# Summing the squares of a norm on VectorE, with one ones-matmul per sub-tile

## The chip, the cores and the metric

The kernel runs on all 8 cores of one Trainium2 chip, each on its own eighth of the frames, with no exchange between the cores. The metric is the device time of the slowest core in microseconds. One execution was also taken by the profiler; all rows below are of its slowest core, core 2. Engines: PE is TensorE's matmuls (PEld its weight loads), DVE is VectorE, ACT is ScalarE, POOL is GpSimd, SP is SyncE.

## The reference

A two-layer trunk over 16384 prompt frames and 8 x 32 sample frames of width 2048. Layer 0 mixes frames with a gated short convolution, layer 1 with causal pooling; each layer also has an MLP of width 8192. What the change touches is the norm, which stands before each mixer and each MLP and at the end:

```python
def rmsnorm(x, g):
    xf = x.astype(jnp.float32)
    r = lax.rsqrt(jnp.mean(xf * xf, axis=-1, keepdims=True) + EPS)
    return (xf * r).astype(x.dtype) * g

def sqrelu_mlp(z, w1, w2):
    h = jax.nn.relu(jnp.einsum('bld,df->blf', z, w1))
    return jnp.einsum('blf,fd->bld', h * h, w2)

def trunk(x, ...):
    for i in range(DEPTH):
        z = rmsnorm(x, mix_norm[i])
        y, st = ...                  # short_conv_mixer for i = 0, pool_mixer for i = 1
        x = x + y
        x = x + sqrelu_mlp(rmsnorm(x, ffn_norm[i]), ffn_w1[i], ffn_w2[i])
    return rmsnorm(x, final_norm), ...
```

## The kernel before

A core works through its frames in two passes of T = 1066 columns. x is held in SBUF with the width on the partitions: 16 chunks (KC) of 128 rows, each 1066 columns of fp32. The columns are cut into three sub-tiles of 356, 355 and 355 (`subs`). A pass is: load and transpose x; norm 0; convolution mixer; norm 2; MLP; norm 1; pool mixer; norm 3; MLP; norm 4; transpose and store. So there are five norms in a pass, ten in all. Norms 0, 2 and 3 (mode "z") write the scaled bf16 copy z that the matmuls read; norm 1 (mode "stats") writes only the reciprocals in rbuf, which the pool mixer applies itself on full rows; norm 4 (mode "final") scales x in place.

The mean over the width is a sum over 16 chunks and over 128 partitions. Per sub-tile ScalarE squares the 16 chunks into bf16 buffers `sq` (three of them, used in turn), and for each TensorE multiplies by a 128 x 128 matrix of ones, adding up in one PSUM bank, so that every partition gets the whole sum. ScalarE takes the square root into `rs` (a single buffer), VectorE the reciprocal into rbuf (line 337), and then VectorE scales the 16 chunks (`stt`, line 266). The line of every matmul is 271, of every ScalarE operation 254, of every `tt` on VectorE 262, since helpers issue them: go by the tiles.

The order on each engine is the order in which the program is written; nothing is rescheduled. `Sched` keeps one counter per engine and gives each instruction the waits that its operands need. TensorE skips waits on itself; VectorE and ScalarE do wait for their own earlier results:

```python
for k, v in d.items():
    if eng == "pe" and k == "e_pe":
        continue
```

So in a norm VectorE's queue holds, sub-tile by sub-tile, what the function writes for it, and TensorE's queue holds the ones-matmuls of all three sub-tiles before the first product of the next stage. Such a product (`w1_group`, `mixer_conv`) runs through the three sub-tiles in turn, with 16 matmuls each that need all chunks of z of that sub-tile. Weights come in slabs by DMA from GpSimd's queue into four buffers.

Of the kernel before, what the change touches and what calls it, by code (L numbers as in the profile page):

```python
# [6 lines left out]
F32 = mybir.dt.float32  # L7
BF16 = mybir.dt.bfloat16
AF = mybir.ActivationFunctionType
ALU = mybir.AluOpType  # L10
# [143 lines left out]
def build_program(cfg):  # L154
    c = cfg
    D, DFF, KC, HC, HG, NG, PGC, T = c.D, c.DFF, c.KC, c.HC, c.HG, c.NG, c.PGC, c.T
# [4 lines left out]
    def dram(name, shape, kind="ExternalInput"):  # L161
        return nc.dram_tensor(name, shape, F32, kind=kind).ap()
# [10 lines left out]
    out = dram("out", [c.NOUT, D], kind="ExternalOutput")  # L173

    with ExitStack() as es:
        def sb(name, shape, dt):
            return es.enter_context(nc.sbuf_tensor(name, shape, dt))
# [6 lines left out]
        mixb = [work[:, i * c.MW:(i + 1) * c.MW] for i in range(6)]  # L184
        stage = [work[:, i * D:(i + 1) * D] for i in range(c.NST)]
        rbuf = sb("rbuf", [128, T], F32)
        NSQ = 3
        SUBW = max(n for _, n in subs)
        sq = [sb(f"sq{i}", [128, SUBW], BF16) for i in range(NSQ)]
        NRT = 2  # L190
        rtb = [sb(f"rt{i}", [128, SUBW], F32) for i in range(NRT)]
        rs = sb("rs", [128, SUBW], F32)
        cv_sb = sb("cv_sb", [128, NVEC * KC], F32)
        ident = sb("ident_sb", [128, 128], F32)
        ones = sb("ones", [128, 128], BF16)
# [7 lines left out]
        ps = es.enter_context(nc.psum_tensor("ps", [128, 8, 512], F32))  # L203

        S = Sched(nc, es)
# [13 lines left out]
        RB = [Res(f"rb{s}") for s in range(NSUB)]  # L219
        SQ = [Res(f"sq{i}") for i in range(NSQ)]  # L220
        RT = [Res(f"rt{i}") for i in range(NRT)]
        RS = Res("rs")
        BANK = [Res(f"bank{i}") for i in range(8)]
        CONST = Res("const")
        TAB = Res("tab")
# [7 lines left out]
        def next_bank():  # L233
            b = state["bank"]
            state["bank"] = (b + 1) % 8
            return b

        def alt_eng():
            state["alt"] ^= 1
            return "act" if state["alt"] else "dve"  # L240
# [4 lines left out]
        def gv(i, m):  # L245
            return cv_sb[:, i * KC + m:i * KC + m + 1]

        def act_fn(out_, in_, func, scale=None, bias=None):
            kw = {}
            if scale is not None:  # L250
                kw["scale"] = scale
            if bias is not None:
                kw["bias"] = bias
            return lambda e: e.activation(out=out_, in_=in_, func=func, **kw)  # L254

        def copy_op(eng, out_, in_, reads, writes):
            if eng == "act":
                return S.op("act", act_fn(out_, in_, AF.Copy), reads, writes)
            return S.op("dve", lambda e: e.tensor_copy(out=out_, in_=in_), reads, writes)  # L259

        def tt(out_, in0, in1, op, reads, writes):
            return S.op("dve", lambda e: e.tensor_tensor(out=out_, in0=in0, in1=in1, op=op),  # L262
                        reads, writes)

        def stt(out_, in0, scalar, in1, op0, op1, reads, writes):
            return S.op("dve", lambda e: e.scalar_tensor_tensor(out=out_, in0=in0, scalar=scalar,  # L266
                                                               in1=in1, op0=op0, op1=op1),
                        reads, writes)

        def mm_fn(out_, lhsT, rhs, start, stop):  # L270
            return lambda e: e.matmul(out_, lhsT, rhs, start=start, stop=stop)  # L271
# [19 lines left out]
        for g, w in enumerate(WINDOWS):  # L291
            S.op("dve", (lambda g, w: lambda e: e.tensor_scalar(
                out=tab[:, g, :], in0=posv[:, :], scalar1=float(w), scalar2=None, op0=ALU.min))(g, w),
# [3 lines left out]
        def load_pass(p):  # L297
            for c0 in range(0, T, 128):
# [8 lines left out]
                for m4 in range(NQ4):  # L307
# [3 lines left out]
                                 ident[:n, :n]) for q in range(4)]  # L311
                    S.op("pe", fns, reads=STAGE[b] + STX[b] + [CONST], writes=[BANK[bank]])
                    src = ps[:, bank, :].rearrange("p (q c) -> p q c", q=4)[:, :, :n]
                    dst = x[:, 4 * m4:4 * m4 + 4, c0:c0 + n]
                    copy_op(alt_eng(), dst, src, [BANK[bank]],
                            [X[4 * m4 + q][s] for q in range(4) for s in ss])
# [8 lines left out]
        def norm(vec_idx, mode):  # L325
            for s, (c0, n) in enumerate(subs):
                bank = next_bank()
                for m in range(KC):
                    qi = state["sq"]
                    state["sq"] = (qi + 1) % NSQ  # L330
                    S.op("act", act_fn(sq[qi][:, :n], x[:, m, c0:c0 + n], AF.Square),
                         [X[m][s]], [SQ[qi]])
                    S.op("pe", mm_fn(ps[:, bank, :n], ones[:, :], sq[qi][:, :n], m == 0, m == KC - 1),
                         [SQ[qi], CONST], [BANK[bank]])
                S.op("act", act_fn(rs[:, :n], ps[:, bank, :n], AF.Sqrt, scale=1.0 / D, bias=EPS),
                     [BANK[bank]], [RS])
                S.op("dve", (lambda c0, n: lambda e: e.reciprocal(out=rbuf[:, c0:c0 + n], in_=rs[:, :n]))(c0, n),  # L337
                     [RS], [RB[s]])
                if mode == "stats":
                    continue  # L340
                for m in range(KC):
                    if mode == "z":
                        stt(z[:, m, c0:c0 + n], x[:, m, c0:c0 + n], gv(vec_idx, m), rbuf[:, c0:c0 + n],
                            ALU.mult, ALU.mult, [X[m][s], RB[s], CONST], [Z[m][s]])
                    else:
                        stt(x[:, m, c0:c0 + n], x[:, m, c0:c0 + n], gv(vec_idx, m), rbuf[:, c0:c0 + n],
                            ALU.mult, ALU.mult, [X[m][s], RB[s], CONST], [X[m][s]])

        def mixer_conv(p):
            csb, ub, cvb = mixb[0:2], mixb[2:4], mixb[4:6]  # L350
            CSB, UB, CVB = MIX[0:2], MIX[2:4], MIX[4:6]
            for mp in range(KC // 2):
                for kind in (1, 2, 0):
# [3 lines left out]
                    for j in range(2):  # L357
                        m = 2 * mp + j
                        for s, (c0, n) in enumerate(subs):
                            bank = next_bank()  # L360
                            fns = [mm_fn(ps[:, bank, :n], view[:, k, j * 128:(j + 1) * 128],
                                         z[:, k, c0:c0 + n], k == 0, k == KC - 1) for k in range(KC)]
                            S.op("pe", fns, [SR] + [Z[k][s] for k in range(KC)], [BANK[bank]])
                            if kind == 1:
                                copy_op("act", csb[j][:, c0:c0 + n], ps[:, bank, :n], [BANK[bank]], [CSB[j]])
                            elif kind == 2:
# [156 lines left out]
        for p in range(2):  # L523
            load_pass(p)
            norm(0, "z")
            mixer_conv(p)
            norm(2, "z")
            ffn(0)
            norm(1, "stats")
            mixer_pool(p)  # L530
            norm(3, "z")
            ffn(1)
            norm(4, "final")
            store_pass(p)
# [62 lines left out]
def run(cfg, inputs):  # L597
    key = (cfg.D, cfg.DFF, cfg.NPC, cfg.NS, cfg.T)
    if key not in _NC_CACHE:
        _NC_CACHE[key] = build_program(cfg)  # L600
    nc = _NC_CACHE[key]
    inputs = {k: np.ascontiguousarray(np.asarray(v, dtype=np.float32)) for k, v in inputs.items()}
    in_maps = [host_inputs(cfg, core, **inputs) for core in range(cfg.ncores)]
    res = run_bass_kernel_spmd(nc, in_maps, core_ids=list(range(cfg.ncores)))
    outs = [r["out"] for r in res.results]
    c = cfg
    n = c.ncores
    y_prompt = np.concatenate([o[0:c.NPC] for o in outs], axis=0)[None]
    y_sample = np.stack([o[c.NPC:c.NPC + c.NS] for o in outs], axis=0)
    b = c.NPC + c.NS  # L610
    conv_p = outs[n - 1][b:b + 2][None, None]
    conv_s = np.stack([o[b + 2:b + 4] for o in outs], axis=0)[None]
    pool_p = outs[n - 1][b + 4:b + 19][None, None]
    pool_s = np.stack([o[b + 19:b + 34] for o in outs], axis=0)[None]
    return (np.ascontiguousarray(y_prompt), np.ascontiguousarray(y_sample), np.ascontiguousarray(conv_p),
            np.ascontiguousarray(pool_p), np.ascontiguousarray(conv_s), np.ascontiguousarray(pool_s))
# [4 lines left out]
```

How the kernel before makes its waits and increments, by code:

```python
    def replay(self, eng, e):  # L143
        for waits, fns, key, inc in self.q[eng]:
            for k, v in waits:
                e.wait_ge(self.h[k], v)
            n = len(fns)
            for i, fn in enumerate(fns):
                inst = fn(e)
                if i == n - 1 and key is not None:
                    inst.then_inc(self.h[key], inc)
```

## Time and profile before

| | |
|---|---|
| Time of the runs shown | 6378.32 us, median of 2 (6277.77 and 6478.88) |
| Profiled execution | 5507.69 us, span 5505.7 us on core 2 (cores 5498.7 to 5505.7) |
| PE busy | 5023.4 us, 91% |
| DVE busy | 2019.3 us, 37% |
| ACT busy | 704.0 us, 13% |
| Ones-matmuls | 480, 412 ns each by the page |
| Squares on ScalarE | 480, 491 ns each |

The busy times are shares of the profiled span; a matmul's duration contains some of its neighbours', because matmuls are pipelined. The two runs shown were not profiled, and the profiled execution lies below both.

### The profile page before, as it was taken

Reading aid. Unit: us, or ns where it says so; the run is one execution under the profiler, and the core shown is the slowest. Engines: PE = TensorE matmul, PEld = TensorE weight load, DVE = VectorE, ACT = ScalarE, POOL = GpSimd, SP = SyncE. Lnnn points to the kernel's source line nnn. Section 1 sums busy time; section 2 is a strip of 40 time slices with the busy share of each in tenths; the row PEclk is TensorE's granted clock in tenths of the full one; section 3 lists DMA queues with packets and bytes.
Section 4 is the critical chain, followed back from the end, with each engine's and each line's share of the span. In section 5 each row is a group of like instructions: output and inputs, shape, how many; then the busy total and the mean of one; then the engine's idle time right before and its main releaser. Section 6 shows DMA issues by size and latency. Waiting matters only on the chain.

```text
span 5505.7 us, 84271 instructions; the slowest of 8 cores (5498.7 to 5505.7 us)
## 1 busy us (share of the span) xinstructions
PE 5023.4 (91%) x32176; PEld 3199.7 (58%) x32176; DVE 2019.3 (37%) x3462; ACT 704.0 (13%) x1545; POOL 338.0 (6%) x332
## 2 busy tenths in 40 slices
PE   3999999999955999999759998999999479999996
PEld 2666566666633666666536665666666246666664
DVE  3222333333367333333532323333333763333334
ACT  2110211100011111100221102110000121110002
POOL 0000000000000000000000000000000000000000
PEclk7999999999977999999869999999999689999997
DMA  4565455555413555555425554555554045555551
GB/s 95 64 75 71 55 75 73 74 71 76 72 21 39 76 70 77 70 76 71 90 88 72 75 72 54 76 71 73 74 73 70 12 54 71 76 71 76 70 77 64
DMA packets 539266, 380.08 MB, mean 69 GB/s; under 512 B 5991, under 2 KB 534631, under 8 KB 534631
## 3 DMA queue, kind: packets, MB, share of 16 engines
q0 software_dynamic: 533632, 339.76, 47.3%
q1 hardware_dynamic: 5245, 34.93, 1.7%
q8 instruction: 269, 4.41, 0.3%
q14 instruction: 120, 0.98, 0.1%
HBM read 697.09 MB, written 17.32 MB: 130 GB/s over the span
## 4 chain that ended last, share of the span: by engine, by line
PE 87%; DVE 8%; DMA 3%; issue 1%; ACT 0%; DVEq 0%; ACTq 0%; SPq 0%
PE ps L271 86%; DVE z L266 3%; DVE work L262 2%; DMA work<-xin 2%; DMA out<-work 1%; DVE rbuf L337 1%; PE ps L274 1%; DVE x L266 1%; DVE work L266 1%; ACT work L254 0%; DMA posv_sb<-posv 0%; DMA ident_sb<-ident 0%; ACT sq L254 0%; ACT rs L254 0%; DVEq L146 0%
## 5 line engine op out<-in xcount | busy, mean ns | idle before, releaser
L271 PE MATMUL ps<-z,slab 128*128 128x355 bf16 (+1 forms) x17280 | 2656.5, 317 | 255.1 <-DVE x L266 155.8
L271 PEld LDWEIGHTS ps<-z,slab 128*128 128x128 bf16 x17280 | 1702.0, 99 | 1204.5 <-issue 261.0
L271 PE MATMUL ps<-scr,slab 128*128 128x355 bf16 (+1 forms) x13824 | 2094.3, 314 | 0.0
L271 PEld LDWEIGHTS ps<-scr,slab 128*128 128x128 bf16 x13824 | 1350.3, 98 | 739.1
L262 DVE TENSOR_TENSOR x<-ps,x 128x355 f32<-128x355 f32 (+1 forms) x1632 | 862.5, 528 | 1209.8 <-PE ps L271 1208.2
L262 DVE TENSOR_TENSOR scr<-ps,rt 128x355 bf16<-128x355 f32 (+1 forms) x768 | 405.9, 529 | 1461.0 <-ACT rt L254 1461.0
L254 ACT ACTIVATE rt<-ps 128x355 f32<-128x355 f32 (+1 forms) x768 | 358.8, 467 | 2948.6 <-PE ps L271 2948.6
L281 POOL DMA_DIRECT2D slab<-w x256 | 258.5, 1010 | 3789.5 <-PE ps L271 3789.5
L254 ACT ACTIVATE sq<-x 128x355 bf16<-128x355 f32 (+1 forms) x480 | 197.1, 491 | 875.2 <-PE ps L271 437.7
L271 PE MATMUL ps<-sq,ones 128*128 128x355 bf16 (+1 forms) x480 | 176.4, 412 | 39.4 <-ACT sq L254 23.3
L262 DVE TENSOR_TENSOR work<-work,ps 128x355 f32<-128x355 f32 (+1 forms) x96 | 50.3, 524 | 344.4 <-PE ps L271 342.8
L274 PE MATMUL ps<-ident_sb,work 128*128 128x128 f32 (+1 forms) x288 | 56.2, 385 | 122.1 <-DMA work<-xin 122.1
L266 DVE SCALAR_TENSOR_TENSOR z<-x,cv_sb,rbuf 128x355 bf16<-128x355 f32 (+1 forms) x288 | 145.6, 586 | 1.9
L271 PEld LDWEIGHTS ps<-sq,ones 128*128 128x128 bf16 x480 | 48.7, 102 | 165.2 <-issue 163.9
L254 ACT ACTIVATE work<-ps 128x356 f32<-128x356 f32 (+3 forms) x134 | 65.2, 504 | 489.2 <-PE ps L271 393.2
L274 PEld LDWEIGHTS ps<-ident_sb,work 128*128 128x128 f32 (+1 forms) x288 | 52.5, 214 | 125.7 <-issue 125.7
L281 POOL DMA_DIRECT2D slab<-w_in x48 | 55.0, 1147 | 907.4 <-PE ps L271 906.5
L262 DVE TENSOR_TENSOR work<-work 128x1066 f32<-128x1066 f32 x80 | 101.6, 1270 | 8.7 <-DVE work L262 0.5
L266 DVE SCALAR_TENSOR_TENSOR work<-work,cv_sb 128x1066 f32<-128x1066 f32 x64 | 85.1, 1329 | 48.0 <-ACT work L254 22.5
L337 DVE RECIPROCAL rbuf<-rs 128x355 f32<-128x355 f32 (+1 forms) x30 | 71.2, 2374 | 82.5 <-ACT rs L254 82.5
L274 PE MATMUL ps<-ident_sb,x 128*128 128x128 f32 (+3 forms) x288 | 48.2, 344 | 49.1 <-DVE work L259 26.1
L262 DVE TENSOR_TENSOR scr<-ps,work 128x355 bf16<-128x355 f32 (+1 forms) x96 | 49.2, 526 | 111.3 <-PE ps L271 111.3
(30 smaller groups left out, 417.6 us busy)
## 6 DMA issues: line engine op xcount, KB each, us to landing
slab<-w POOLq DMA_DIRECT2D x256, 1024.0 KB, 10.4
slab<-w_in POOLq DMA_DIRECT2D x48, 1024.0 KB, 10.7
work<-xin SPq DMA_DIRECT2D x16, 1024.0 KB
slab<-w_out POOLq DMA_DIRECT2D x16, 1024.0 KB, 9.6
out<-work SPq DMA_DIRECT2D x15, 1024.0 KB
slab<-pool_w POOLq DMA_DIRECT2D x8, 512.0 KB, 5.7
out<-work SPq DMA_DIRECT2D x1, 832.0 KB
work<-xin SPq DMA_DIRECT2D x2, 336.0 KB
```

Source lines behind the costliest of these rows:

```text
L254: return lambda e: e.activation(out=out_, in_=in_, func=func, **kw)
L262: return S.op("dve", lambda e: e.tensor_tensor(out=out_, in0=in0, in1=in1, op=op), reads, writes)
L266: return S.op("dve", lambda e: e.scalar_tensor_tensor(out=out_, in0=in0, scalar=scalar, in1=in1, op0=op0, op1=op1), reads, writes)
L271: return lambda e: e.matmul(out_, lhsT, rhs, start=start, stop=stop)
L274: return lambda e: e.transpose(out_, in_, idn)
L281: S.dma("pool", lambda e: e.dma_start(out=view, in_=src_ap), slab_sem[i], reads=(), writes=[SLABR[i]])
L337: S.op("dve", (lambda c0, n: lambda e: e.reciprocal(out=rbuf[:, c0:c0 + n], in_=rs[:, :n]))(c0, n), [RS], [RB[s]])
```

## The change

The sixteen squares of a sub-tile are no longer sent to TensorE one by one. VectorE turns the first into an fp32 tile `acc`, adds the next fourteen to it, and writes the last sum as bf16 into `accb`; one matmul with the matrix of ones then sums that over the partitions. There are two buffers `sq` in place of three. `acc` and `accb` exist once.

```diff
-        NSQ = 3
+        NSQ = 2
...
+        acc = sb("acc", [128, SUBW], F32)
+        accb = sb("accb", [128, SUBW], BF16)
...
                     S.op("act", act_fn(sq[qi][:, :n], x[:, m, c0:c0 + n], AF.Square),
                          [X[m][s]], [SQ[qi]])
-                    S.op("pe", mm_fn(ps[:, bank, :n], ones[:, :], sq[qi][:, :n], m == 0, m == KC - 1),
-                         [SQ[qi], CONST], [BANK[bank]])
+                    if m == 0:
+                        S.op("dve", (lambda qi, n: lambda e: e.tensor_copy(out=acc[:, :n], in_=sq[qi][:, :n]))(qi, n),
+                             [SQ[qi]], [ACC])
+                    elif m < KC - 1:
+                        tt(acc[:, :n], acc[:, :n], sq[qi][:, :n], ALU.add, [ACC, SQ[qi]], [ACC])
+                    else:
+                        tt(accb[:, :n], acc[:, :n], sq[qi][:, :n], ALU.add, [ACC, SQ[qi]], [ACCB])
+                S.op("pe", mm_fn(ps[:, bank, :n], ones[:, :], accb[:, :n], True, True),
+                     [ACCB, CONST], [BANK[bank]])
```

VectorE in the first norm before the MLP, before the change: the last adds into x of the stage ahead, then reciprocal and scalings, sub-tile after sub-tile. In brackets is what a row waits for: s_pe, s_act, s_dve are the counters of TensorE, ScalarE and VectorE.

```order
L262 TENSOR_TENSOR x<-ps,x 128x356 [waits s_pe]
L262 TENSOR_TENSOR x<-ps,x 128x355 [waits s_pe] x2
L337 RECIPROCAL rbuf<-rs 128x356 [waits s_act]
L266 SCALAR_TENSOR_TENSOR z<-x,cv_sb,rbuf 128x356 [waits s_dve]
L266 SCALAR_TENSOR_TENSOR z<-x,cv_sb,rbuf 128x356 x15
L337 RECIPROCAL rbuf<-rs 128x355 [waits s_act]
```

The same place of VectorE with the change (line numbers are those of the changed file):

```order
L266 TENSOR_TENSOR x<-ps,x 128x356 [waits s_pe]
L266 TENSOR_TENSOR x<-ps,x 128x355 [waits s_pe] x2
L338 CAST acc<-sq 128x356 [waits s_act]
L266 TENSOR_TENSOR acc<-acc,sq 128x356 [waits s_dve,s_act] x14
L266 TENSOR_TENSOR accb<-acc,sq 128x356 [waits s_dve,s_act]
L348 RECIPROCAL rbuf<-rs 128x356 [waits s_act]
L270 SCALAR_TENSOR_TENSOR z<-x,cv_sb,rbuf 128x356 [waits s_dve]
L270 SCALAR_TENSOR_TENSOR z<-x,cv_sb,rbuf 128x356 x15
L338 CAST acc<-sq 128x355 [waits s_act]
L266 TENSOR_TENSOR acc<-acc,sq 128x355 [waits s_dve,s_act] x14
L266 TENSOR_TENSOR accb<-acc,sq 128x355 [waits s_dve,s_act,s_pe]
L348 RECIPROCAL rbuf<-rs 128x355 [waits s_act]
```

A copy and fifteen adds now stand ahead of each reciprocal, those of the second sub-tile behind the scalings of the first.

TensorE in the first norm of the program, at its end and where the next stage begins, before the change (z,slab are the stage's products, d_slab0 a slab's DMA):

```order
L271 MATMUL ps<-sq,ones 128x356 [waits s_act] x16
L271 MATMUL ps<-sq,ones 128x355 [waits s_act,s_dve]
L271 MATMUL ps<-sq,ones 128x355 [waits s_act] x31
L271 MATMUL ps<-z,slab 128x356 [waits d_slab0,s_dve]
L271 MATMUL ps<-z,slab 128x356 x15
L271 MATMUL ps<-z,slab 128x355 [waits s_dve]
```

And with the change:

```order
L275 MATMUL ps<-accb,ones 128x356 [waits s_dve,s_act]
L275 MATMUL ps<-accb,ones 128x355 [waits s_dve]
L275 MATMUL ps<-accb,ones 128x355 [waits s_dve,s_act]
L275 MATMUL ps<-z,slab 128x356 [waits d_slab0]
L275 MATMUL ps<-z,slab 128x356 x15
L275 MATMUL ps<-z,slab 128x355 [waits s_act]
```

The 48 ones-matmuls of the norm are three. The first product no longer waits for VectorE itself, because the third ones-matmul ahead of it already waits for a later point of VectorE's queue.

## Rows read from the trace of the kernel before

**Rows 1.** The page: the chain's shares of the span by engine and by line.
```profile
PE 87%; DVE 8%; DMA 3%; issue 1%; ACT 0%; DVEq 0%; ACTq 0%; SPq 0%
PE ps L271 86%; DVE z L266 3%; DVE work L262 2%; DMA work<-xin 2%; DMA out<-work 1%; DVE rbuf L337 1%; PE ps L274 1%; DVE x L266 1%; DVE work L266 1%; ACT work L254 0%; DMA posv_sb<-posv 0%; DMA ident_sb<-ident 0%; ACT sq L254 0%; ACT rs L254 0%; DVEq L146 0%
```

**Rows 2.** Windows: norm 2, MLP, norm 1, pool mixer's VectorE part.
```profile
core 2: us, PE busy (x) PEld busy (x) DVE busy (x) ACT busy (x) POOL busy (x), PEclk, DMA share, GB/s
...
603.30:641.70 38.40, 25.13 (x83) 8.80 (x81) 31.89 (x53) 20.44 (x50) 1.14 (x1) 0.68 0.24 28
641.70:1567.00 925.30, 925.30 (x6114) 597.99 (x6115) 303.65 (x575) 90.27 (x193) 62.30 (x63) 1.00 0.52 71
1567.00:1591.10 24.10, 16.64 (x48) 4.52 (x45) 7.66 (x4) 19.36 (x48) 0.74 (x1) 0.69 0.14 23
1591.10:1694.60 103.50, 7.37 (x32) 3.90 (x33) 95.85 (x106) 0.00 (x0) 0.00 (x0) 0.53 0.00 0
```

**Rows 3.** Timeline of norm 2: start, length, engine, line, tiles, count, idle before.
```profile
603.59 0.53 DVE L262 TENSOR_TENSOR x<-ps,x 128x355 f32<-128x355 f32 x1 [1.90 <-PE ps L271]
603.73 5.17 ACT L254 ACTIVATE sq<-x 128x356 bf16<-128x356 f32 x13 [98.16 <-PE ps L271]
...
609.46 0.47 ACT L254 ACTIVATE rs<-ps 128x356 f32<-128x356 f32 x1 [0.55 <-PE ps L271]
...
610.03 2.38 DVE L337 RECIPROCAL rbuf<-rs 128x356 f32<-128x356 f32 x1 [5.91 <-ACT rs L254]
...
612.51 8.09 DVE L266 SCALAR_TENSOR_TENSOR z<-x,cv_sb,rbuf 128x356 bf16<-128x356 f32 x16
...
620.52 2.37 DVE L337 RECIPROCAL rbuf<-rs 128x355 f32<-128x355 f32 x1
...
624.53 3.92 PE L271 MATMUL ps<-z,slab 128*128 128x356 bf16 x16
...
630.99 2.37 DVE L337 RECIPROCAL rbuf<-rs 128x355 f32<-128x355 f32 x1
...
631.22 3.96 PE L271 MATMUL ps<-z,slab 128*128 128x355 bf16 x16 [2.77 <-DVE z L266]
633.46 8.09 DVE L266 SCALAR_TENSOR_TENSOR z<-x,cv_sb,rbuf 128x355 bf16<-128x355 f32 x16
...
641.69 8.53 PE L271 MATMUL ps<-z,slab 128*128 128x355 bf16 x47 [6.51 <-DVE z L266]
```

**Rows 4.** Groups by line and shape: busy us, mean ns, idle before.
```profile
L262 DVE TENSOR_TENSOR x<-ps,x 128x355 f32<-128x355 f32 x1088 | 574.7, 528 | 825.3 <-PE ps L271 825.3
...
L254 ACT ACTIVATE sq<-x 128x355 bf16<-128x355 f32 x320 | 130.7, 493 | 0.6 <-ACT sq L254 0.2
...
L262 DVE TENSOR_TENSOR work<-work 128x1066 f32<-128x1066 f32 x80 | 101.6, 1270 | 8.7 <-DVE work L262 0.5
L266 DVE SCALAR_TENSOR_TENSOR z<-x,cv_sb,rbuf 128x355 bf16<-128x355 f32 x192 | 97.0, 587 | 1.2
...
L337 DVE RECIPROCAL rbuf<-rs 128x355 f32<-128x355 f32 x20 | 47.5, 2373 | 21.2 <-ACT rs L254 21.2
...
L337 DVE RECIPROCAL rbuf<-rs 128x356 f32<-128x356 f32 x10 | 23.8, 2378 | 61.4 <-ACT rs L254 61.4
...
L262 DVE TENSOR_TENSOR tmp<-work,tab 128x15 f32<-128x15 f32 x16 | 2.7, 168 | 0.0
...
L322 DVE COPY zh<-x 128x240 f32<-128x240 f32 x1 | 0.3, 281 | 0.0
L320 DVE COPY uh<-x 128x32 f32<-128x32 f32 x1 | 0.2, 183 | 0.1
```

**Rows 5.** Timeline of the pool mixer: four adds, each reading the one before.
```profile
4408.10 5.39 DVE L262 TENSOR_TENSOR work<-work 128x1066 f32<-128x1066 f32 x4
```

**Rows 6.** Windows at the start of the MLP, columns as in rows 2.
```profile
641.70:646.00 4.30, 4.30 (x21) 2.39 (x22) 0.72 (x2) 0.25 (x1) 0.00 (x0) 0.70 0.01 4
646.00:650.00 4.00, 4.00 (x28) 2.62 (x27) 1.06 (x2) 0.69 (x2) 0.00 (x0) 1.00 0.00 0
```

More of the change, by code:

```diff
@@ L222, in build_program @@
         RS = Res("rs")
+        ACC = Res("acc")
+        ACCB = Res("accb")
         BANK = [Res(f"bank{i}") for i in range(8)]
```

## The prediction

> **What bounds the kernel now.** I read the chain of waits first. 87% of the span is TensorE's, nearly all of it the large matmuls of line 271, and VectorE holds 8% [rows 1]. Then the stages: in the long ones TensorE is busy without a hole at a granted clock of 1.00, and a norm is a pause of 24 to 38 us between two of them, in which VectorE (31.89 of 38.4 us) or ScalarE (19.36 of 24.1 us) works and TensorE mostly waits [rows 2]. So what the change is worth is read inside a norm, and TensorE's share of the whole says nothing about it.
>
> The timeline of one norm shows three sub-tiles [rows 3]. For the first, the last add into x ends at 603.59 + 0.53 = 604.12; sixteen squares and sixteen ones-matmuls run as a pair of streams; the square root ends at 609.93, and the reciprocal starts at 610.03. From there VectorE never pauses: reciprocal and sixteen scalings repeat, and the starts of the reciprocals (610.03, 620.52, 630.99) lie 10.48 apart. The squares of sub-tiles two and three are done in ScalarE's and TensorE's time beside it: they cost nothing today. TensorE takes up the next stage with the first sub-tile at 624.53, as soon as its ones-matmuls are through, waits again for each later one, and starts the last third at 641.69, right after the last scaling. In a norm VectorE is the bound, with the statistics of two sub-tiles of three hidden behind it.
>
> The totals are in the table by shape [rows 4]: the ten reciprocals of 356 columns are the first sub-tiles of the ten norms, and VectorE idled 61.4 us before them; the twenty of 355 columns are the others, with 21.2 us, which must lie in the two statistics-only norms, since with scalings between no second or third reciprocal waits [rows 3]. So **82.6 us** is all that statistics cost VectorE's path now, in thirty sub-tiles.
>
> **What the change removes.** 450 of 480 ones-matmuls. They fill a pause of TensorE; where they are on the path (the first sub-tiles, and the statistics-only norms) they are inside the 82.6 us, so removing them is booked there once and nowhere else. Squares and square roots stay in number.
>
> **What it adds.** On VectorE, per sub-tile, one copy that turns bf16 into fp32, then fifteen adds, each of which reads the sum that the add before it wrote and so waits for it; then a path of one matmul, one square root, and only then the reciprocal. All of it stands in VectorE's one queue between the scalings of two sub-tiles, so nothing hides it: of sub-tile two the adds begin when sub-tile one has been scaled, as the order shows. Call the adds C and the way through TensorE and ScalarE R.
>
> *An add.* The kernel has no add of 355 columns from SBUF alone. With one operand in PSUM it takes 528 ns [rows 4]. From SBUF one of 1066 columns takes 1270 ns and one of 15 columns 168 [rows 4], so a column costs 1102 / 1051 = 1.049 ns, and 355 of them 168 + 340 x 1.049 = 525 by estimate. The two agree: 0.527 us.
>
> *The gap between linked adds.* Four linked adds took 5.39 us, so a start follows a start after (5.39 - 1.27) / 3 = 1.373, which is 0.103 over the duration [rows 5]. Unlinked scalings of 355 columns overlap instead: sixteen in 8.09 us, 0.506 each, under their duration of 587 ns [rows 3, 4]. The new adds are linked, so 0.527 + 0.103 = **0.63 us**. Each also waits for its square. A hop from one engine to another is 0.10, as from the square root's end to the reciprocal (609.93 to 610.03). With two square buffers one round is add, hop, square, hop: 0.527 + 0.1 + 0.493 + 0.1 = 1.22 for two steps, 0.61 each, just under 0.63; it does not bind, but barely.
>
> *The copy.* Small copies out of SBUF took 183 ns for 32 columns and 281 for 240 [rows 4], 0.471 ns a column, hence 183 + 323 x 0.471 = 0.335 us; at an add's price 0.527.
>
> C = 0.335 + 15 x 0.63 = **9.8 us**. Ends: 16 x 0.506 = 8.1 if links cost nothing; 16 x (0.527 + 0.2) = 11.6 if each add pays two hops.
>
> *R.* Now the last square of the first sub-tile ends at 603.73 + 5.17 = 608.90, and the reciprocal starts at 610.03: matmul, square root and three hops in 1.13 us [rows 3]. The new path is the same with VectorE at its head: **1.2 us**, between 1.13 and 1.3 (not quite two hops more). VectorE has nothing to do in it, since its next instruction is that reciprocal.
>
> **Sum.** Thirty sub-tiles now put C + R = 11.0 us ahead of their reciprocal, in place of 82.6 in all: 30 x 11.0 - 82.6 = **+247 us**. Eight norms with scaling pay about 27 each (first sub-tile 11.0 - 6.1 = 4.9, then twice 11.0), the two others about 17.
>
> **Who waits behind it.** TensorE's queue holds the three ones-matmuls of a norm ahead of the next stage, so the third, which needs the adds of sub-tile three, now also holds up the products of sub-tiles one and two. These are 32 matmuls, which now take 3.92 and 3.96 us [rows 3], and between that third ones-matmul and the last scaling they have square root, reciprocal and scalings, some 11 us. So they stay covered, with 3 us to spare. The first 4.3 us of the stage now run at a clock of 0.70 with 21 matmuls, the next 4.0 at 1.00 with 28 [rows 6], a loss of about 1.3 us per norm; afterwards TensorE has just worked (better) after a longer rest (worse): 6 x 1.3 = 8 us either way, taken as zero. ScalarE waits for adds with its squares, but nothing else of it is due. The DMA engines are little used in a norm (share 0.24 [rows 2]); SP's stores and loads after the final norm only move with it. In the pool mixer TensorE rests for 103 us in any case [rows 2], so there the +17 is simply passed on.
>
> **Which time.** The profiled execution took 5507.7 us (span 5505.7), so the sum gives 5755 there. The runs shown are 16% longer, 6277.8 and 6478.9, and have no rows of their own. All terms are durations of VectorE, ScalarE and hops, so I add the +247 unchanged to their median 6378.3: **6625 us**, 3.9% slower. If everything stretched with the run it would be +286.
>
> **Rivals.**
> *Links cost nothing.* The adds then follow each other like the scalings, C = 8.1, and 30 x (8.1 + 1.13) - 82.6 = +194: 6572. For it stands only that pitch of unlinked instructions; [rows 5] speaks against it. The Trainium skill, page "VectorE: DVE Perf Modes", section "The DRAIN you can't avoid", has this rule: an instruction waits for the pipe ahead of it to empty in any case, so the semaphore comes free, and one should cut the count of instructions, not of semaphores. By that rule it is this rival; the trace disagrees as to the semaphore (0.103 us a link), while the count, 480 more, speaks against the change either way.
> *Links cost double,* or the two square buffers bind: C = 11.6, R = 1.3, +304: 6682. The margin of 0.02 us above is what speaks for it.
> *VectorE adds at its copy's rate:* 0.335 each with no gap, C = 5.4, +113: 6491, within 2%. Every fp32 add in the trace is slower.
> *Not slower: the pause pays back.* Something makes the runs shown 871 us longer than the profiled execution. If it is TensorE's own load, ten pauses of some 25 us more, in which it does a sixteenth of its ones-matmuls, could make the long stages after them faster. The point from which it decides: 247 of the 871 us, 28%. In the profile the granted clock of the long stages is 1.00 already, and nothing is left to give back there.
> That the change does something else is out: the order has it as written.
>
> **How the numbers follow.** Chances: forecast 0.65, free links 0.12, double links 0.12, copy's rate 0.04, payback 0.07. The range goes from the lower run shown with the copy's rate (6278 + 113) to the upper with double links (6479 + 304) and the 8 us of clock: 6390 to 6790. A difference below 2% is about what this measurement cannot tell from none; the two runs shown differ by 3.2% themselves. Slower by more than 2%: the first three cases, less a little for that scatter, 0.87; within 2%: copy's rate and part of the payback, 0.10; faster 0.03.
>
> **What the changed profile would show.** Span 5700 to 5815; 30 ones-matmuls out of the fp32 sums' bf16 copy; VectorE's busy time up by 30 x 0.335 + 450 x 0.527 = 247 us; adds at 0.52 to 0.53 us that start 0.63 apart; 11 us between the last scaling of a sub-tile and the next reciprocal; the norm of [rows 3] ending at about 668.5 instead of 641.7. I am wrong if adds overlap (start to start under 0.52), if they wait for squares, or if the long stages change their time.

## The result, and the profile after

The change makes the kernel slower: 1.049 times the time of before, 95% interval 1.041 to 1.057. The forecast had the direction right and the size somewhat low (1.039 to 1.045 in its two readings); its time was wrong. It said 6625 us in a range of 6390 to 6790; the median of twelve executions was 6062.9 us, and of ten executions before 5802.5.

One thing is needed to read these numbers: in many executions, before and after alike, the cores of one die or of both run at a lower granted clock and the time is up to 18% longer (the two runs shown ahead of the prediction, 14 and 18% longer, count among them), so from here on only executions at the higher clock are compared, or in runs 1 and 7 a core that ran at it. Those executions lie at 5505.5 to 5508.7 us before and at 5792.1 to 5796.4 after. The profiled executions were 5507.7 us (span 5505.7) and 5792.1 us (span 5790.6): 284.4 us, where the sum had +247.

The page of the changed kernel, whose slowest core is core 6: busy times by engine (us, share of the span, instructions), then the chain of waits by engine and by line.

```profile
span 5790.6 us, 84264 instructions; the slowest of 8 cores (5784.3 to 5790.6 us)
...
PE 4857.8 (84%) x31726; PEld 3154.8 (54%) x31726; DVE 2265.0 (39%) x3942; ACT 744.3 (13%) x1545; POOL 337.4 (6%) x332
...
PE 81%; DVE 12%; DMA 3%; issue 2%; ACT 1%; DVEq 0%; ACTq 0%; SPq 0%
```

TensorE does 450 instructions less and is busy 166 us less, and the kernel is slower. The chain that ended last lost nothing by that: VectorE's share of it rose from 8% [rows 1] to 12%, and VectorE is busy 245.7 us more (2265.0 - 2019.3), which the prediction had at 247.

The timeline of the same norm as [rows 3] (norm 2 of the first pass; start, length, engine, line, tiles, count, idle time before and what ended it):

```profile
635.91 0.53 DVE L266 TENSOR_TENSOR x<-ps,x 128x355 f32<-128x355 f32 x1 [1.90 <-PE ps L275]
636.35 0.34 DVE L338 CAST acc<-sq 128x356 f32<-128x356 bf16 x1
...
637.91 0.53 DVE L266 TENSOR_TENSOR acc<-acc,sq 128x356 f32<-128x356 f32 x1 [0.17 <-DVE acc L266]
638.59 0.50 ACT L258 ACTIVATE sq<-x 128x356 bf16<-128x356 f32 x1 [0.20 <-DVE acc L266]
638.62 0.53 DVE L266 TENSOR_TENSOR acc<-acc,sq 128x356 f32<-128x356 f32 x1 [0.17 <-DVE acc L266]
...
647.04 0.53 DVE L266 TENSOR_TENSOR accb<-acc,sq 128x356 bf16<-128x356 f32 x1 [0.17 <-DVE acc L266]
647.72 0.45 PE L275 MATMUL ps<-accb,ones 128*128 128x356 bf16 x1 [11.92 <-DVE accb L266]
648.27 0.47 ACT L258 ACTIVATE rs<-ps 128x356 f32<-128x356 f32 x1 [1.45 <-PE ps L275]
...
648.84 2.38 DVE L348 RECIPROCAL rbuf<-rs 128x356 f32<-128x356 f32 x1 [1.27 <-ACT rs L258]
651.32 8.09 DVE L270 SCALAR_TENSOR_TENSOR z<-x,cv_sb,rbuf 128x356 bf16<-128x356 f32 x16
659.33 0.33 DVE L338 CAST acc<-sq 128x355 f32<-128x355 bf16 x1
...
671.67 2.38 DVE L348 RECIPROCAL rbuf<-rs 128x355 f32<-128x355 f32 x1 [1.27 <-ACT rs L258]
...
693.48 7.24 PE L275 MATMUL ps<-z,slab 128*128 128x356 bf16 x32
...
705.07 10.19 PE L275 MATMUL ps<-z,slab 128*128 128x355 bf16 x56 [4.35 <-DVE z L270]
```

The reciprocals are no longer 10.48 us apart but 22.83 (648.84 to 671.67): between the last scaling of a sub-tile (659.41) and the next reciprocal lie 12.26 us, the copy, fifteen adds, and 1.27 in which VectorE waits for the lone matmul and the square root. An add lasts 0.53 us and the next starts 0.70 us after the start of this one (637.91 to 638.62), not 0.63. From the last add into x to the last third of the next stage it is 68.6 us (636.44 to 705.07), where it was 37.6. TensorE's products of sub-tiles one and two run in 7.24 us behind the third ones-matmul and then wait 4.35 for the last scaling: they stay covered.

The groups by line and shape that answer to [rows 4] (busy us, mean ns, idle before):

```profile
L266 DVE TENSOR_TENSOR acc<-acc,sq 128x355 f32<-128x355 f32 x280 | 147.9, 528 | 49.6 <-DVE acc L266 45.2 <-DVE acc L338 3.5 <-ACT sq L258 1.0
...
L266 DVE TENSOR_TENSOR acc<-acc,sq 128x356 f32<-128x356 f32 x140 | 74.1, 529 | 26.3 <-DVE acc L266 22.7 <-DVE acc L338 2.4 <-ACT sq L258 1.2
...
L348 DVE RECIPROCAL rbuf<-rs 128x355 f32<-128x355 f32 x20 | 47.5, 2376 | 25.6 <-ACT rs L258 25.6
L348 DVE RECIPROCAL rbuf<-rs 128x356 f32<-128x356 f32 x10 | 23.8, 2378 | 12.9 <-ACT rs L258 12.9
...
L266 DVE TENSOR_TENSOR accb<-acc,sq 128x355 bf16<-128x355 f32 x20 | 10.6, 531 | 4.8 <-DVE acc L266 4.8
...
L266 DVE TENSOR_TENSOR accb<-acc,sq 128x356 bf16<-128x356 f32 x10 | 5.3, 530 | 1.7 <-DVE acc L266 1.7
```

The adds' durations are as forecast. The idle time before them is 49.6 + 26.3 + 4.8 + 1.7 = 82.4 us, 0.183 for each of 450, where the forecast had 0.103. The waits before the thirty reciprocals are 38.5 us, 1.28 each, where it had 1.2. The long stages did not change. The first MLP as the chain of waits has it, before and then with the change (start, length, engine, line):

```profile
641.69 925.35 PE ps L271 x6113
705.07 925.49 PE ps L275 x6112
```

Its granted clock is 1.00 with the change too, as in [rows 2].

### The profile page after: what moved, and what is told of

It is laid out like the page before. It is cut to its first block, busy times and chain, and to the rows that moved or that the text cites. A ratio compares the mean times of both kernels' runs of the same rounds, so it can differ in the third digit from the quotient of the medians.

```text
span 5790.6 us, 84264 instructions; the slowest of 8 cores (5784.3 to 5790.6 us)
## 1 busy us (share of the span) xinstructions
PE 4857.8 (84%) x31726; PEld 3154.8 (54%) x31726; DVE 2265.0 (39%) x3942; ACT 744.3 (13%) x1545; POOL 337.4 (6%) x332
## 4 chain that ended last, share of the span: by engine, by line
PE 81%; DVE 12%; DMA 3%; issue 2%; ACT 1%; DVEq 0%; ACTq 0%; SPq 0%
PE ps L275 80%; DVE acc L266 4%; DVE z L270 3%; DVE work L266 2%; DVE x L270 1%; DMA work<-xin 1%; PE ps L278 1%; DVE rbuf L348 1%; DMA out<-work 1%; DVE work L270 1%; DVEq L146 0%; DVE accb L266 0%; ACT rs L258 0%; ACT work L258 0%; DMA posv_sb<-posv 0%
## 5 line engine op out<-in xcount | busy, mean ns | idle before, releaser
L275 PE MATMUL ps<-accb,ones 128*128 128x355 bf16 (+1 forms) x30 | 13.7, 455 | 532.6 <-DVE accb L266 532.6
L258 ACT ACTIVATE sq<-x 128x355 bf16<-128x355 f32 (+1 forms) x480 | 237.4, 500 | 1141.8 <-DVE acc L338 650.6
L266 DVE TENSOR_TENSOR acc<-acc,sq 128x355 f32<-128x355 f32 (+1 forms) x420 | 222.0, 529 | 75.9 <-DVE acc L266 67.8
L348 DVE RECIPROCAL rbuf<-rs 128x355 f32<-128x355 f32 (+1 forms) x30 | 71.3, 2376 | 38.5 <-ACT rs L258 38.5
```

## The experiments

A measured time is the span of the slowest core in one profiled execution, in runs 1 and 7 that of core 5; the ninth has further executions. The change is the span of 5790.6 us, the kernel before that of 5505.7.

**1. Four square buffers.** What makes a gap of 0.17 us between linked adds: the waits themselves, or two square buffers?

```diff
-        NSQ = 2
+        NSQ = 4
...
-        sq = [sb(f"sq{i}", [128, SUBW], BF16) for i in range(NSQ)]
+        sq = [scr[:, i, 0:SUBW] for i in range(NSQ)]
...
```

> The changed kernel with four square buffers in turn in place of two (they lie in scr, which is free during a norm); its computation is whole. In the changed kernel the adds start 0.70 us apart, 0.17 over their duration, where 0.63 was forecast. Theory A, each add pays for two waits one after the other (the add before it, then its square): the pitch stays 0.70 and the span within 10 us of the changed kernel's 5790.6. Theory B, the round through two square buffers (add 0.53, hop 0.15, square 0.50, hop 0.22 for two steps, 1.40) sets it: pitch 0.63, 450 x 0.07 = 32 us less, span about 5759.

Measured: 5792.5 us on core 5, the changed kernel's time. The groups of core 5:

```profile
L266 DVE TENSOR_TENSOR acc<-acc,scr 128x355 f32<-128x355 f32 x280 | 147.8, 528 | 49.2 <-DVE acc L266 45.5 <-DVE acc L338 3.5 <-ACT scr L258 0.2
```

The idle time before these adds is 49.2 us in place of 49.6, 0.2 of it put down to squares. The buffers are not it: theory B falls.

**2. One wait for each add.** All sixteen squares are written first, and the copy alone waits for the last of them (`tok`).

```diff
...
-                    S.op("act", act_fn(sq[qi][:, :n], x[:, m, c0:c0 + n], AF.Square),
-                         [X[m][s]], [SQ[qi]])
+                    tok = S.op("act", act_fn(scr[:, m, c0:c0 + n], x[:, m, c0:c0 + n], AF.Square),
+                               [X[m][s]], [SCR[m][s]])
...
+                             [SQT], [ACC], extra=[tok])
...
```

> The changed kernel with all sixteen squares of a sub-tile in buffers of their own (in scr), and the first copy waiting for the last square, so that the adds wait for nothing but the add before them. Computation whole. Theory A (two waits in a row): pitch falls from 0.70 to 0.63, and the time from the last scaling to the next reciprocal from 12.3 to 11.2 us; the first sub-tile of each norm pays 0.5 to 2 us for waiting for its last square; together 12 to 27 us less than the changed kernel, span 5763 to 5778. If the gap of 0.17 is the price of a link alone, with nothing for the second wait: pitch 0.70 and a span of 5790 to 5810.

Measured: span 5789.5 us, no gain where 12 to 27 us were expected, but the pitch (from start to start) is as theory A has it. Timeline of the second sub-tile of norm 2, then two groups:

```profile
661.76 8.76 DVE L266 TENSOR_TENSOR acc<-acc,scr 128x355 f32<-128x355 f32 x14
```

```profile
L338 DVE CAST acc<-scr 128x355 f32<-128x355 bf16 x20 | 6.7, 337 | 15.6 <-ACT scr L258 15.6
...
L338 DVE CAST acc<-scr 128x356 f32<-128x356 bf16 x10 | 4.1, 407 | 14.9 <-ACT scr L258 14.9
```

Fourteen linked adds take 8.76 us, (8.76 - 0.53) / 13 = 0.633 from start to start: a gap of 0.104, that of [rows 5]. So a link costs 0.10, and the second wait another 0.07. The gain, 450 x 0.07 = 32 us, went into waiting for the last square before the copy, 30.5 us, of which 15.6 lie in sub-tiles two and three and were not in the expectation: 3.9 us each in the two statistics-only norms, where no scalings hide the squares.

**3. Two running sums.** Even and odd chunks go into sums of their own.

```diff
...
+                    a, AR = acs[m % 2], ACS[m % 2]
+                    if m < 2:
...
+                        tt(a[:, :n], a[:, :n], sq[qi][:, :n], ALU.add, [AR, SQ[qi]], [AR])
+                tt(accb[:, :n], acc[:, :n], acc1[:, :n], ALU.add, ACS, [ACCB])
```

> The changed kernel with four square buffers and two running sums, for even and odd chunks, added at the end: two copies, fourteen adds, one more add. Each add is linked to the one two before it, which has ended. Computation whole. If the gap is a wait for the add just before (theory A): pitch 0.53 to 0.58, adds of a sub-tile 9.1 in place of 11.2 us, 30 x 2.1 = 63 less, span about 5728 (5710 to 5745). If a wait costs the same though what it waits for is done: pitch 0.70, one instruction more in each sub-tile, span about 5803.

Measured: span 5686.3 us, 104 less than the change, more than expected. Timeline of the second sub-tile:

```profile
645.88 0.59 DVE L342 CAST acc<-scr 128x355 f32<-128x355 bf16 x2
646.39 6.22 DVE L269 TENSOR_TENSOR acc<-acc,scr 128x355 f32<-128x355 f32 x14
652.78 0.53 DVE L269 TENSOR_TENSOR accb<-acc 128x355 bf16<-128x355 f32 x1 [0.17 <-DVE acc L269]
```

Adds that are not linked to the one just ahead overlap: (6.22 - 0.52) / 13 = 0.438 us from start to start, under their duration of 0.522, though each still carries both waits. The overlap of 0.08 is that of the scalings, which carry no wait (0.506 under 0.587). A wait for what is long done costs nothing that can be seen, then, and of the 0.70 us of an add 0.26 comes from waiting for the one just ahead. I had taken the pitch of the scalings, 0.506, as the lower end; an add's is lower still.

**4. The adds alone, on top of the sixteen matmuls.**

```diff
...
+                    S.op("pe", mm_fn(ps[:, bank, :n], ones[:, :], sq[qi][:, :n], m == 0, m == KC - 1),
+                         [SQ[qi], CONST], [BANK[bank]])
...
-                S.op("pe", mm_fn(ps[:, bank, :n], ones[:, :], accb[:, :n], True, True),
-                     [ACCB, CONST], [BANK[bank]])
```

> One part of the change alone: the sixteen ones-matmuls and three square buffers of the kernel before stay and make the sum, and VectorE does its sixteen operations as well, into tiles that nothing reads. Main theory, the cost is the adds in VectorE's queue ahead of the reciprocal: 11.2 us of adds and about 0.6 until the reciprocal (the last matmul runs beside the last add), 30 x 11.8 - 82.6 = 271 us over the kernel before, span about 5777 (5755 to 5795). Rival, the loss lies with TensorE (the lone matmul's way, a colder clock after a longer rest): the adds alone cost at most 60 us, span under 5565.

Measured: span 5742.9 us, +237 over before. Groups:

```profile
L348 DVE RECIPROCAL rbuf<-rs 128x355 f32<-128x355 f32 x20 | 47.4, 2368 | 0.0
L348 DVE RECIPROCAL rbuf<-rs 128x356 f32<-128x356 f32 x10 | 23.7, 2371 | 0.0
```

No reciprocal waits: the sixteenth matmul and the root are through by the time the last add ends. So the adds are 237 of the 285 us, and the way through matmul and root (38.5 us of waits in the changed kernel, none here) most of the rest. The rival, that the adds alone cost at most 60 us, falls. The expected 271 us were 34 too much: 18 for the 0.6 us before each reciprocal that are not there, and most of the rest because copy and adds take 10.85 us (651.95 to 662.80 in norm 2), not 11.2.

**5. The removed matmuls alone.** Fifteen of sixteen cut to 32 columns, in the kernel before.

```diff
-                    S.op("pe", mm_fn(ps[:, bank, :n], ones[:, :], sq[qi][:, :n], m == 0, m == KC - 1),
+                    nn = n if m == KC - 1 else 32
+                    S.op("pe", mm_fn(ps[:, bank, :nn], ones[:, :], sq[qi][:, :nn], True, True),
```

> The other part alone: the kernel before with fifteen of the sixteen ones-matmuls of a sub-tile cut to 32 columns, each writing by itself, so that the sum holds the last chunk only (the norm's mean is left incomplete); no adds on VectorE. Main theory, the removed matmuls are worth nothing, since where they are on the path ScalarE's squares (0.41 us each) set the pace: span within 10 us of 5505.7. Rival, they set the pace of the first sub-tiles: up to 30 us less, about 5476.

Measured: span 5500.6 us, 5 less than before. Groups:

```profile
L271 PE MATMUL ps<-sq,ones 128*128 128x32 bf16 x450 | 80.2, 184 | 111.0 <-ACT sq L254 109.2
...
L338 DVE RECIPROCAL rbuf<-rs 128x356 f32<-128x356 f32 x10 | 23.8, 2378 | 61.0 <-ACT rs L254 61.0
```

TensorE now waits for squares, and the first reciprocals still wait 61.0 us, 61.4 in [rows 4]. What the change takes away from TensorE is worth 5 us at most.

**6. Sums first.** The changed kernel with VectorE's order in a norm turned.

```diff
+            sums(0)      # squares, adds, lone matmul
+            root(0)
+            sums(1)
+            recip(0)
+            root(1)
+            sums(2)
+            recip(1)
+            root(2)
+            scale(0)
+            recip(2)
+            scale(1)
+            scale(2)
```

> The changed kernel with the order of VectorE's work in a norm turned: adds of all three sub-tiles, the reciprocals between them, then the scalings, so that VectorE has something to do while the lone matmul and the square root run. Computation whole. If the way through TensorE and ScalarE (1.27 us a sub-tile) lies on the path as forecast: 30 x 1.27 = 38 us less at most, 24 to 38, span 5753 to 5767. If it doesn't, or TensorE loses by getting its first sub-tile later: 5790 or more.

Measured: span 5772.8 us, 18 less than the change, under what was expected. Groups:

```profile
L358 DVE RECIPROCAL rbuf<-rs 128x355 f32<-128x355 f32 x20 | 47.4, 2369 | 1.3 <-ACT rs L258 1.3
...
L341 DVE CAST acc<-sq 128x355 f32<-128x355 bf16 x20 | 6.9, 345 | 28.7 <-ACT sq L258 28.7
```

The waits before the reciprocals went, 38.5 to 1.3, but 28.7 us of new waits stand before the copies. They wait for squares, and those stand on ScalarE behind a square root that itself waits: for the lone matmul, and from the second sub-tile on also for the reciprocal ahead, since `rs` exists once (64.7 us of idle time before the twenty roots of 355 columns are put down to that). The tenth run tests that.

**7. Squares ahead, in the kernel before.**

```diff
-                    S.op("act", act_fn(sq[qi][:, :n], x[:, m, c0:c0 + n], AF.Square),
-                         [X[m][s]], [SQ[qi]])
+                    sqt, SQT = scr[:, m, c0:c0 + n], SCR[m][s]
+                    S.op("act", act_fn(sqt, x[:, m, c0:c0 + n], AF.Square), [X[m][s]], [SQT])
...
```

> The kernel before with one thing changed: sixteen square buffers (in scr) in place of three, so that ScalarE can square chunks while the stage ahead still runs, and TensorE finds them waiting. Computation whole. If the 61.4 us that VectorE idles before the first reciprocals are the pace of squares behind three buffers: about 3 us less in each of ten norms, 30 us, span about 5476 (5465 to 5490). If x's last chunk or TensorE's sixteen matmuls set it: no change, 5500 to 5510.

Measured: 5472.6 us on core 5, 29 less than the same core before (5501.7), close to the 30 expected; the 33 that the ninth run starts from is against the slowest core. The wait before the first reciprocals fell from 61.4 to 33.1 us:

```profile
L335 DVE RECIPROCAL rbuf<-rs 128x356 f32<-128x356 f32 x10 | 23.8, 2378 | 33.1 <-ACT rs L254 33.1
```

In [rows 3] only thirteen squares of the first sub-tile run in the norm: three were done ahead, and the fourth waited for a buffer that the first ones-matmul frees, which stands behind all products of the stage ahead (98.16 <-PE). The squares ended 4.78 us after the last add into x (604.12 to 608.90). With sixteen buffers they end 0.96 after it (604.35 to 605.31).

**8. The adds on GpSimd.** The copy and the adds are issued there, with the same operands; `ttp` is `tt` on GpSimd.

```diff
...
-                        tt(acc[:, :n], acc[:, :n], sq[qi][:, :n], ALU.add, [ACC, SQ[qi]], [ACC])
+                        ttp(acc[:, :n], acc[:, :n], sq[qi][:, :n], ALU.add, [ACC, SQ[qi]], [ACC])
...
```

> The changed kernel with the copy and the adds on GpSimd, which idles in a norm, so that the sums of sub-tiles two and three run beside VectorE's scalings. Computation whole. No row has an add on GpSimd. If one takes up to 0.65 us, the sums hide behind 10.5 us of scalings: a norm is 11 + 1.2 + 3 x 10.5 = 44 us, some 24 less than with the change, span about 5600. At 1.0 us GpSimd's three sums in a row set a norm, 3 x 17 + 12 = 63, span about 5740. At 1.5 us or more, or if both engines slow each other: slower than the change, over 5800.

Measured: span 5685.1 us, 105 less than the change, 179 more than before. Groups, then the timeline in norm 2:

```profile
L270 POOL TENSOR_TENSOR acc<-acc,sq 128x355 f32<-128x355 f32 x280 | 248.2, 886 | 58.4 <-POOL acc L270 54.0 <-POOL acc L342 4.5
...
L274 DVE SCALAR_TENSOR_TENSOR z<-x,cv_sb,rbuf 128x356 bf16<-128x356 f32 x96 | 98.1, 1093 | 0.6
```

```profile
615.88 2.38 DVE L352 RECIPROCAL rbuf<-rs 128x356 f32<-128x356 f32 x1 [0.18 <-ACT rs L258]
...
637.20 16.30 DVE L274 SCALAR_TENSOR_TENSOR z<-x,cv_sb,rbuf 128x355 bf16<-128x355 f32 x16
...
652.07 4.61 POOL L289 DMA_DIRECT2D slab<-w  x4
...
656.03 8.09 DVE L274 SCALAR_TENSOR_TENSOR z<-x,cv_sb,rbuf 128x355 bf16<-128x355 f32 x16
...
672.01 8.22 PE L279 MATMUL ps<-z,slab 128*128 128x356 bf16 x43 [19.17 <-DMA slab<-w]
```

No case of the expectation fits. An add takes 0.89 us and starts 1.10 after the one ahead, and VectorE is slowed, yet the span is well under 5740. The sum of the first sub-tile runs beside the last adds into x, so the first reciprocal waits 0.18 us where it waited 5.91 before the change; the others do run beside the scalings. But sixteen scalings take 16.30 us beside GpSimd's adds and 8.09 without. And the weight slabs, which go through GpSimd's queue behind the adds (issued from 652.07 on), come late: TensorE starts at 672.01, 7.9 us after the last scaling.

**9. Squares ahead, timed.** The seventh kernel again.

> The kernel of the run with sixteen square buffers on the kernel before, once more and timed against it. Its undisturbed cores stood at 5472 us, 33 us under the kernel before: ratio 0.994, the interval's end under 1. If those 33 us were chance of that execution: ratio 1.000.

Measured: two executions at 5478.0 and 5479.8 us against three of before at 5507.5 to 5508.1, a ratio between 0.9945 and 0.9950; the span is 5477.9, 28 less than before. With so few of them I give no interval, but the two groups lie 28 us apart and are 2 us wide. It is 0.5% faster than the kernel before, and of the complete kernels here the only one that is faster.

**10. Sums first, square roots late.** The sixth kernel with the next sub-tile's squares ahead of each square root.

```diff
...
             sums(0)
-            root(0)
             sums(1)
+            root(0)
             recip(0)
-            root(1)
             sums(2)
+            root(1)
             recip(1)
```

> The changed kernel with sums first, and each square root written behind the squares of the next sub-tile on ScalarE, so that these squares no longer stand in its queue behind a root that waits for the lone matmul. Computation whole. With sums first alone, 37 us of waits before the reciprocals went, but 29 us came back before the first copies, which waited for squares. If that queue is the reason: both waits gone, 33 to 38 us under the changed kernel, span 5752 to 5758. If the squares wait for something else: 5770 as with sums first alone.

Measured: span 5747.8 us, 43 less than the change (33 to 38 were expected) and 25 less than the sixth. The waits before the copies are down from 28.7 us to 1.2, and those before the reciprocals stay at 1.3. ScalarE's queue was the reason. The waits account for 37 of the 43 us; about 6 more come from what stands behind a reciprocal. In the changed kernel that is the scaling that needs it, 2.48 us after its start (648.84 to 651.32); here it is other work, after 2.29 (650.35 to 652.64), thirty times.

## Why the prediction was wrong in its time, low in one term, and otherwise right in its mechanism

**Which time.** This step failed: the base to which the sum was added. The sum was made against the profiled execution and gave 5755 us there; then I added it to 6378.3, the median of the runs shown, as if those were the kernel's time. The profiled executions took 5507.7 before and 5792.1 with the change, and the median over all twelve executions, 6062.9, lies below the range of 6390 to 6790 as well. The runs shown differed by 3.2% between themselves and lay 14 and 18% above the profiled execution: that should have put the profiled time inside the range, as an execution already seen. With the base of the profile alone the range would have been 5620 to 5820, and would have held the 5792.1, but not the median of all executions; only a range over both bases, 5620 to 6790, holds both. That the other reading of the sum, +286 if everything stretched with the run, is what was measured is chance: the 284.9 are of executions that are not longer, and the difference to 247 is another (see the link below). What made the runs shown longer was not tried.

**What bounds a norm.** Right. VectorE is on the path from the last add into x to the last scaling, but for the wait before the first reciprocal, 28 us of which the squares' three buffers had caused (run 7). The adds alone, with all sixteen matmuls in place, cost 237 us (run 4).

**What is removed.** Right: worth 5 us at most (run 5).

**The add.** Right: 528 ns, where two rows gave 527.

**The link.** The mis-sized term of the sum. I took 0.103 from a chain in which an add waits for one thing only. The new adds wait for the sum before and for the square, and the gap is 0.17, of which 0.10 is the link and 0.07 the second wait (runs 1 and 2). Measured over all 450 adds it is 0.183: 450 x 0.080 = 36 us more than forecast. The rival of double links had nearly the right size per link (0.2) and 304 us in all, nearer to the 285 measured than the 247; the order's rows had shown both waits, s_dve and s_act, so it was there to be taken.

**The two square buffers.** Named as barely not binding; they do not bind (run 1), so that half of the rival of double links falls.

**Free links.** The rival by which a link costs nothing falls: 0.438 us from start to start without one, 0.633 with, 0.70 with a second wait on top. The Trainium skill's rule in "VectorE: DVE Perf Modes", section "The DRAIN you can't avoid", that the next instruction does not start before the pipe is empty and the semaphore comes free, does not hold for these adds (the section itself has an operation that is not held start earlier): without a link to the one ahead they start 0.08 us before it ends, and with it they start 0.20 us later than without. Nor is it the count of instructions that decides, as the prediction has that rule go on: run 3 has one more in each sub-tile than the change and is 104 us faster.

**R.** 1.28 for 1.2: 2 us. It is on the path: 37 us of its 38.5 go if the order of both VectorE and ScalarE lets other work fill it (runs 6 and 10).

**Who waits behind it.** The products of sub-tiles one and two stay covered, as forecast. The clock term, taken as zero, is small: the first 4.3 us of the MLP now hold 19 matmuls at a granted clock of 0.63, where it was 21 at 0.70 [rows 6]. At the 7 matmuls a us that follow there, that is 0.3 us for each of six norms, an estimate of 2 us in all. The end of the norm of [rows 3], forecast at 668.5, came at 705.07: the forecast put in this norm's own part only (27, measured 31.1 us), and left out the delay from norm 0, which lies ahead of it in the pass (32.3 us).

**The sum, with the two terms as measured:** 247 + 36 + 2 = 285 against 284.9 in the spans.

**Payback** falls where it could be read: the first MLP took 925.49 us, 925.35 before. Whether it plays a part in the longer runs stays open.

## What to carry to other kernels

Ask which engine is on the path in the stage that a change touches: here 166 us of TensorE's time were taken out of a pause and 246 us put on the engine that the pause waits for. A chain of small linked operations is priced by its links as well as by its durations, and a second wait behind one that has just come true has a price too. Two running sums took 104 us off; taking one wait away took nothing, because the copy then waited for all squares; and a change of order was only worth its price when the second engine's queue was turned as well. None of the kernels that sum on VectorE or GpSimd came below the kernel before: the best stand at 5685 and 5686 us. Two sums and the turned order together were not run. And where the runs shown and the profiled execution disagree by more than their scatter, keep both as bases until something tells them apart.

## What the runs showed of the hardware

A scaling of 355 columns (two SBUF inputs, VectorE) took 1.02 us from start to start while GpSimd added in SBUF (sixteen in 16.30 us), 0.51 otherwise (8.09; run 8). The Trainium skill, page "SBUF — State Buffer", section "SBUF: two separate sides", has it that a VectorE operation with two SBUF inputs and a GpSimd operation that reads SBUF share a port pair as an exclusive lock, the loser waiting the whole instruction out. The doubled time agrees with that; no run here takes the operands apart.

A wait on something long done cost VectorE nothing that can be seen (run 3: 0.438 us from start to start, under a duration of 0.522), while a second wait behind one that had just come true cost 0.07 us (0.70 in run 1, 0.633 in run 2).
